# Two transformer blocks on one core: layer norms 0 to 2 applied to what the next two weight chunks give

## The chip, the cores and the metric

One NeuronCore of a Trainium2 chip (trn2), with TensorE (PE), VectorE (DVE), ScalarE (ACT), GpSimd (POOL) and SyncE (SP), which issues most of the DMA transfers. The whole program is one launch. The metric is the device time of a run in microseconds; the kernel before takes 2172.28 us, the median of 3 runs (2170.14 to 2173.66).

## The reference, cut to what matters

A stream x of 512 tokens by 1024 features passes through a first block of two layers (a short convolution mixer, then an attention with forget gates, each followed by an FFN) and a second block, which the change does not touch. Layer norms stand behind each mixer and each FFN of the first block. They are numbered 0 to 3 here: 0 after the convolution mixer, 1 after the first FFN, 2 after the attention, 3 after the second FFN.

```python
def layer_norm(x, g, b):
    xf = x.astype(jnp.float32)
    mu = jnp.mean(xf, axis=-1, keepdims=True)
    var = jnp.mean(jnp.square(xf - mu), axis=-1, keepdims=True)
    return (xf - mu) * lax.rsqrt(var + LN_EPS) * g + b

def modulate(x, shift, scale):
    return x * (1.0 + scale[:, None, :]) + shift[:, None, :]

def swiglu(h, w_gate, w_up, w_down):
    return (jax.nn.silu(h @ w_gate) * (h @ w_up)) @ w_down

for l in range(DEPTH):                       # DEPTH = 2
    sh1, sc1, g1, sh2, sc2, g2 = jnp.split(c_act @ w_ada[l] + b_ada[l], N_MOD, axis=-1)
    h = modulate(x, sh1, sc1)
    y = ...                                  # l = 0: short_conv_mixer; l = 1: forgetting_attention
    x = layer_norm(DEEPNORM_ALPHA * x + g1[:, None, :] * y, ln1_g[l], ln1_b[l])
    h = modulate(x, sh2, sc2)
    y = swiglu(h, ffn_w_gate[l], ffn_w_up[l], ffn_w_down[l])
    x = layer_norm(DEEPNORM_ALPHA * x + g2[:, None, :] * y, ln2_g[l], ln2_b[l])
```

What multiplies the weights after a norm is h = (x - mu) * inv_dev * a + b, where a and b are one number per feature (the norm's gain and bias with the modulation's scale and shift).

## The kernel before, in words

The stream lies in SBUF as eight tiles X[d] of 128 features by 512 tokens. All products run over *chunks* of weights, 256 output columns by 1024 inputs, in one fixed list, the plan; a chunk has an index i in it. SyncE loads chunk after chunk into three raw slots (w_raw 49 to 51). `cut` splits a raw chunk in two parts: ScalarE writes the high part (w_hi 52 or 53, L1223), VectorE the low part (w_lo 54 or 55, L1678). The operands of a product are split in the same way into H_hi and H_lo. A product (`product`, L672, L675, L678) is three matmuls per input tile k and per half of the chunk's columns: high by high, high by low, low by high; that is 48 matmuls of 512 moving columns a chunk. Each half of a chunk fills one PSUM bank; banks 0 to 3 serve in turn, so that chunk i + 2 needs the two banks of chunk i emptied. On ScalarE and VectorE `take(i)` makes both engines cut chunk i + 1 before they empty chunk i.

The engines run each their own program, written out by hand in one function apiece, and each works strictly in its order. They meet at semaphores only (`due` gives the waits, `mark` the marks). Each of the first 48 chunks has a *modulation step* in VectorE's program too (`mod_step`, L1698 and L1702): it adds one fourth of the product of c_act with a slab of w_ada, which SyncE loads in turn with the weights, into mod_acc; the load of step g waits until step g - 2 is done. After every fourth step TensorE sums mod_acc over the partitions in `mod_sum` (L651), at the start of `take`, before the chunk's product.

A layer norm n is spread over the engines. `residual` adds the mixer's or FFN's output to the stream (VectorE, L1817). `ln_mean` (L727 on bank 4) takes a shift from the first two tiles, which ScalarE copies to SBUF and VectorE subtracts (L1773). ScalarE squares each tile (L1249), GpSimd adds up the first six tiles and their squares, and `ln_sums` on TensorE takes the means (L727, bank 6) and the column sums (L705, bank 5) of three parts: GpSimd's total, tile 6 and tile 7. VectorE and ScalarE make 1/deviation of the sums (`ln_root`, L1268), VectorE writes four diagonals (L1754), TensorE spreads them over the partitions into bank 4 (L712). VectorE then centres each tile with the mean and scales it with 1/deviation (L1798), ScalarE makes the high operand (L1243), GpSimd the full operand (L2307) and VectorE the low one (L1748), tile after tile. TensorE's first product after the norm starts with the first of these. Behind norm 0 and norm 2 come the FFN's chunks gate 0, up 0, gate 1, up 1 and so on, whose banks are emptied by ScalarE (silu of the gate) and VectorE (times the up part, L1835); behind norm 1 come four chunks of the queries, copied out by ScalarE (L1232), and after those the product with the forget weights (L793).

## Time and profile before

| | time or busy time | share of the span |
|---|---|---|
| runs (median of 3) | 2172.28 us (2170.14 to 2173.66) | |
| profiled execution | 2170.23 us | |
| its span | 2168.4 us | |
| PE (matmuls) | 2037.1 us, x9877 | 94% |
| PEld (weight loads) | 1670.5 us | 77% |
| DVE | 985.1 us, x1324 | 45% |
| ACT | 684.5 us, x911 | 32% |
| POOL | 340.0 us, x271 | 16% |
| DMA | 237.59 MB, mean 110 GB/s | |

The span runs from the first to the last instruction of the profiled execution; the 1.8 us beyond it belong to the run's time and to no engine. Busy shares are means over the whole program. PE and PEld are the two halves of TensorE: its matmuls, whose listed durations overlap their neighbours', and the loading of stationary operands, which goes on beside them. A group of matmuls with one stationary column can be listed with two entries for each instruction (x8 in the program, x16 in the trace). Times in a timeline are counted from the span's start.

### The profile page before, as it was taken

To read this page: it belongs to the slowest core of one execution; us is meant where nothing else is said; L and a number is where in the kernel's file an instruction comes from. 1 tells how busy PE (TensorE), PEld (TensorE's weight loads), DVE (VectorE), ACT (ScalarE), POOL (GpSimd) and SP (SyncE) were. 2 spreads that over 40 slices of the span, in tenths; PEclk is the share of its full clock that TensorE was granted. 3 is DMA by queue.
4 is the path that set the end of the run, shared out by engine and by line. 5 is a ranking of instruction groups with operands and counts; after the bars stand their busy time and mean duration, and the time that the engine had idled before them with its cause. 6 is when DMAs were issued, how large, how long until landed. Compare 5 with 4: busy or idle time off the path is not lost.

```text
span 2168.4 us, 23984 instructions
## 1 busy us (share of the span) xinstructions
PE 2037.1 (94%) x9877; PEld 1670.5 (77%) x9877; DVE 985.1 (45%) x1324; ACT 684.5 (32%) x911; POOL 340.0 (16%) x271
## 2 busy tenths in 40 slices
PE   4999899999989999989999998998977899999988
PEld 3888788888867777668888877976756788888877
DVE  5656744554553455462232245446465432232243
ACT  2222322122223544332222222445532332222242
POOL 2302421000031210330100032001101201000120
PEclk8999799999999999999999997999978899999999
DMA  8554265655422221123233221421201142232231
GB/s 324 194 194 155 96 215 170 206 207 187 131 90 84 79 98 59 59 60 99 78 114 97 84 91 32 135 88 40 69 20 59 39 126 88 89 115 90 83 99 39
DMA packets 186095, 237.59 MB, mean 110 GB/s; under 512 B 8680, under 2 KB 167154, under 8 KB 185730
## 3 DMA queue, kind: packets, MB, share of 16 engines
q1 hardware_dynamic: 184240, 234.94, 32.9%
q8 instruction: 78, 1.28, 0.3%
q10 hardware_dynamic: 1746, 1.11, 0.2%
q14 instruction: 31, 0.25, 0.0%
HBM read 231.80 MB, written 4.24 MB: 109 GB/s over the span
## 4 chain that ended last, share of the span: by engine, by line
PE 87%; DVE 6%; issue 3%; ACT 2%; POOL 1%; DMA 1%; ACTq 0%; DVEq 0%; POOLq 0%
PE bank L678 22%; PE bank L675 22%; PE bank L672 22%; PE bank L705 2%; DVE w_lo L1678 1%; PE bank L651 1%; PE bank L814 1%; ACT w_hi L1223 1%; PE bank L852 1%; PE bank L876 1%; PE bank L840 1%; PE bank L712 1%; PE bank L880 1%; PE bank L877 1%; PE bank L1120 1%
## 5 line engine op out<-in xcount | busy, mean ns | idle before, releaser
L1678 DVE TENSOR_TENSOR w_lo<-w_raw,w_hi 128x2048 fp32r<-128x2048 f32 (+2 forms) x170 | 369.0, 2171 | 554.7 <-ACT w_hi L1223 543.6
L672 PE MATMUL bank<-operand_hi,w_hi 128*128 128x512 f32 x1464 | 579.4, 396 | 13.8 <-issue 7.8
L675 PE MATMUL bank<-operand_hi,w_lo 128*128 128x512 f32 x1464 | 577.3, 394 | 4.6 <-DVE w_lo L1678 4.6
L678 PE MATMUL bank<-operand_lo,w_hi 128*128 128x512 f32 x1464 | 577.6, 395 | 2.5 <-DVE operand_lo L1748 1.9
L1223 ACT ACTIVATE w_hi<-w_raw 128x2048 fp32r<-128x2048 f32 (+2 forms) x170 | 297.1, 1749 | 275.6 <-PE bank L678 167.3
L672 PEld LDWEIGHTS bank<-operand_hi,w_hi 128*128 128x128 f32 x1464 | 279.5, 191 | 73.5 <-issue 13.7
L678 PEld LDWEIGHTS bank<-operand_lo,w_hi 128*128 128x128 f32 x1464 | 278.9, 190 | 66.3 <-DVE operand_lo L1748 6.1
L675 PEld LDWEIGHTS bank<-operand_hi,w_lo 128*128 128x128 f32 x1464 | 279.4, 191 | 64.8 <-DVE w_lo L1678 6.3
L675 PE MATMUL bank<-hidden_hi,w_lo 128*128 128x512 f32 x664 | 259.7, 391 | 6.6 <-DVE w_lo L1678 6.5
L672 PE MATMUL bank<-hidden_hi,w_hi 128*128 128x512 f32 x664 | 261.3, 393 | 1.6 <-ACT w_hi L1223 1.6
L678 PE MATMUL bank<-hidden_lo,w_hi 128*128 128x512 f32 x640 | 249.6, 390 | 0.0
L2321 POOL TENSOR_TENSOR hidden_lo<-scratch,hidden_hi 128x512 fp32r<-128x512 f32 x76 | 96.9, 1299 | 929.9 <-DVE scratch L1835 810.5
L675 PEld LDWEIGHTS bank<-hidden_hi,w_lo 128*128 128x128 f32 x664 | 125.0, 188 | 35.4 <-DVE w_lo L1678 9.0
L1232 ACT ACTIVATE scratch<-bank 128x512 f32<-128x512 f32 x95 | 56.2, 597 | 300.5 <-PE bank L678 290.6
L1238 ACT ACTIVATE hidden_hi<-scratch 128x512 fp32r<-128x512 f32 x76 | 48.0, 632 | 325.8 <-DVE scratch L1835 286.3
L672 PEld LDWEIGHTS bank<-hidden_hi,w_hi 128*128 128x128 f32 x664 | 124.9, 188 | 29.6 <-ACT w_hi L1223 3.1
L678 PEld LDWEIGHTS bank<-hidden_lo,w_hi 128*128 128x128 f32 x640 | 120.5, 188 | 25.0
L1835 DVE TENSOR_TENSOR scratch<-bank,scratch 128x512 f32<-128x512 f32 x66 | 45.2, 691 | 158.2 <-PE bank L678 158.2
L1702 DVE SCALAR_TENSOR_TENSOR mod_acc<-mod_raw,c_act,mod_acc 128x1024 f32<-128x1024 f32 x87 | 114.3, 1313 | 4.1 <-DMA mod_raw<-in_w_ada_dram 2.3
L1249 ACT ACTIVATE scratch<-stream 128x512 f32<-128x512 f32 x56 | 35.1, 632 | 133.5 <-DVE stream L1773 67.8
L2326 POOL TENSOR_TENSOR scratch<-scratch 128x512 f32<-128x512 f32 x30 | 51.4, 1715 | 54.7 <-ACT scratch L1249 54.4
L1817 DVE SCALAR_TENSOR_TENSOR stream<-bank,modulations,stream 128x512 f32<-128x512 f32 x48 | 35.1, 748 | 52.4 <-PE bank L678 50.9
(340 smaller groups left out, 2286.7 us busy)
## 6 DMA issues: line engine op xcount, KB each, us to landing
mod_raw<-in_w_ada_dram SPq DMA_DIRECT2D x42, 1024.0 KB, 5.8
w_raw<-in_ffn_w_gate_dram SPq DMA_DIRECT2D x22, 1024.0 KB, 5.4
w_raw<-in_ffn_w_up_dram SPq DMA_DIRECT2D x22, 1024.0 KB, 5.4
w_raw<-in_conv_w_in_dram SPq DMA_DIRECT2D x12, 1024.0 KB, 5.2
w_raw<-in_ffn_w_down_dram SPq DMA_DIRECT2D x16, 768.0 KB, 4.4
w_raw<-in_w_in_dram SPq DMA_DIRECT2D x12, 1024.0 KB, 5.4
w_raw<-in_w_gate_dram SPq DMA_DIRECT2D x11, 1024.0 KB, 5.3
w_raw<-in_w_up_dram SPq DMA_DIRECT2D x11, 1024.0 KB, 5.4
```

The source lines that it names most:

```text
L672: e.matmul(bank, wh[:, k, c], hi[k], start=first, stop=False)
L675: e.matmul(bank, wl[:, k, c], hi[k], start=False, stop=False)
L678: ins = e.matmul(bank, wh[:, k, c], lo[k], start=False, stop=stop and last)
L705: ins = e.matmul(bank[:, c0 + i:c0 + i + 1], ap[0:rows_, i * P:(i + 1) * P], cst[0:rows_, C_ONES:C_ONES + 1], start=first and i == 0 and c ...
L1223: e.activation(w_hi[i % 2][:, 0:n], w_raw[i % 3][:, 0:n], ACT.Copy).then_inc(*mark(hi_cut, "hi", i))
L1232: e.activation(dst, bank_at(pos)[:, :], func, scale=scale).then_inc(*mark(act_moved, *event))
L1238: e.activation(dst, src, ACT.Copy).then_inc(*mark(act_operand, *event))
L1678: e.tensor_tensor(w_lo[i % 2][:, 0:n], w_raw[i % 3][:, 0:n], w_hi[i % 2][:, 0:n].bitcast(F32), ALU.subtract).then_inc(*mark(lo_cut, "lo", i))
L1702: e.scalar_tensor_tensor(out=acc[:, :], in0=w, scalar=ck, in1=acc[:, :], op0=ALU.mult, op1=ALU.add).then_inc(*mark(dve_mods, "mod_used" if ...
L1835: e.tensor_tensor(prod_ring[count % 4], bank_at(pos)[:, :], gate_ring[count % 4], ALU.mult).then_inc(*mark(dve_bank, "prod", name, count))
L2321: e.tensor_tensor(dst, full, hi.bitcast(F32), ALU.subtract).then_inc(*mark(pool_operand, *event))
L2326: e.tensor_tensor(dst, a, b, ALU.add).then_inc(*mark(pool_stream, *event))
```

## The change

Before, nothing multiplies weights between the end of a residual and the first normalised operand. After the change the first two chunks behind norms 0, 1 and 2 are multiplied by the *raw* stream: tile d scaled by a alone, neither centred nor divided by the deviation. Since h @ W = inv_dev * (raw @ W) - inv_dev * mu * (a @ W) + b @ W, the outputs are put right afterwards, with two numbers for each output column: the sums a @ W and b @ W. The third and later chunks use the normalised operands as before.

In the parts:

- TensorE: `norm_products` takes the place of `ln_sums` and of the first two products. `norm_rows_of` computes the rows a @ W and b @ W: the stationary operand is norm_w (a and b in high and low part, 4 or 2 columns), the moving one the cut weights (256 columns), 16 matmuls per chunk into bank 7. `norm_columns` turns the rows copied out into columns of bank 5 (4 matmuls). The column sums of the norm are made within the first product, before its last tile, and in one part, as GpSimd adds up all eight tiles for norms 0 to 2. The spread comes behind the second chunk's weight sums. `ln_mean` and `ln_spread` are as before in what they compute.
- ScalarE: in the residual each square is followed by a raw high operand (L1330 after). The chunk that is second behind the norm is cut right after the residual's last product, no longer behind the norm's operands. It copies the rows of sums (L1406) and 1/deviation to SBUF (L1414), cuts the third chunk between root and operands and the fourth behind them. The shift is no longer copied to SBUF.
- VectorE: it subtracts the shift straight from PSUM, makes the raw low operands (x a - H_hi, no GpSimd operand) in the residual, the two low parts of weights at the same places as ScalarE cuts, and mean_dev, minus the mean times 1/deviation. It empties the four banks of the first two chunks: `norm_out` is a multiplication by inv_dev (L1886) and an addition of a-sum times mean_dev (L1889); the bias and the product gate by up, or the bias and the scaling of a query, are a third operation (L1903 for the up part). The first chunk's two banks are emptied behind the third scaled tile, the second chunk's behind the low part of the fourth chunk's weights.
- GpSimd: two more adds of tiles and squares per norm.
- Norm 3 changes only in that its shift comes from PSUM.

```diff
+    def norm_rows_of(n, x):
+        i = NORM_FIRST[n][x]
+        wh, wl = w_tile(i, False), w_tile(i, True)
...
+        for k in range(DT):
+            e.matmul(B[7][0:4, COL:2 * COL], norm_w[:, k, :], wh[:, k, :], start=k == 0, stop=False, skip_group_check=True)
+            ins = e.matmul(B[7][0:2, COL:2 * COL], norm_w[:, k, 0:2], wl[:, k, :], start=False, stop=k == DT - 1, skip_group_check=True)
+        ins.then_inc(*mark(sums_full, "norm_rows_in", n, x))
+    def norm_columns(n, x):
...
+        for b in range(2):
+            c0 = 16 + 4 * x + 2 * b
+            for part in range(2):
+                ins = e.matmul(B[5][:, c0:c0 + 2], norm_rows[:, x * COL + b * P:x * COL + (b + 1) * P], ident[0:4, 2 * part:2 * part + 2],
+                               start=part == 0, stop=part == 1, skip_group_check=True)
+        ins.then_inc(*mark(sums_full, "norm_columns", n, x))
+    def norm_products(n):
+        i, u = NORM_FIRST[n]
+        raw, raw_lo = (lambda k: ("raw", n, k)), (lambda k: ("raw_lo", n, k))
+        take(i)
+        norm_rows_of(n, 0)
+        product(i, H_hi, H_lo, raw, raw_lo, stop=False, order=range(DT - 1))
+        ln_sums(n)
+        product(i, H_hi, H_lo, raw, raw_lo, start=False, order=[DT - 1])
+        take(u)
+        norm_rows_of(n, 1)
+        ln_spread(n)
+        norm_columns(n, 0)
+        product(u, H_hi, H_lo, raw, raw_lo, tiles_of=n)
+        norm_columns(n, 1)
...
     def ln_gather(n, d):
         if d == 2:
             e.preload_act_table_set("sqrt_and_others")
-            for s in due(seen, ("ln_mean", n)):
-                e.wait_ge(*s)
-            e.activation(x_shift, B[4][:, :], ACT.Copy, scale=D / (2 * P)).then_inc(*mark(act_moved, "shift", n))
+            if n < 3:
...
+                e.activation(norm_w[:, :, 0:2], cols[:, 6 * n * DT:(6 * n + 2) * DT].rearrange("p (c k) -> p k c", c=2), ACT.Copy).then_inc(
+                    *mark(act_operand, "norm_w_hi", n))
         for i in range(0 if d == 2 else d, d + 1) if d >= 2 else ():
             dst = x_squares if i == 0 else sq_ring[(i - 1) % 2]
             square(dst, X[i], ("sq", n, i), ("shifted", n, i), sq_free(n, i))
+            if n < 3:
...
+                e.activation(H_hi[i], X[i], ACT.Identity, scale=col_at(n, 0)[:, i:i + 1]).then_inc(*mark(act_operand, "raw", n, i))
...
     def residual(name, parts, n_ln=None, rms=None):
         for c, i in enumerate(where[name]):
             take(i)
+            if n_ln is not None and n_ln < 3 and i == where[name][-1]:
+                cut(i + 2)
...
-    def ln_operand(n, sets=True):
+    def ln_operand(n, gates=None):
+        def rows_moved(x):
+            for s in due(seen, ("norm_rows_in", n, x)):
+                e.wait_ge(*s)
+            e.activation(norm_rows[:, x * COL:(x + 1) * COL], B[7][0:4, COL:2 * COL], ACT.Copy).then_inc(*mark(act_moved, "norm_rows", n, x))
+        rows_moved(0)
         ln_root(n)
-        if sets:
-            for d in range(DT):
-                operand_hi(("h", "ln", n), d, col_at(n, 0), col_at(n, 1), ("normed", n, d), ("ln_cols", n))
-    ln_operand(0)
-    ffn("ffn0", 1)
+        cut(NORM_FIRST[n][1] + 1)
+        rows_moved(1)
...
+        e.activation(inv_dev, B[4][:, :], ACT.Copy).then_inc(*mark(act_moved, "dev_moved", n))
+        for d in range(DT):
+            operand_hi(("h", "ln", n), d, col_at(n, 0), col_at(n, 1), ("normed", n, d), ("ln_cols", n), ("tile_used", n, d))
+            if d == 2 and gates is not None:
+                for b in range(2):
...
+                    e.activation(gate_ring[b], gate_ring[b], ACT.Silu, bias=norm_b(0, b)).then_inc(*mark(act_curve, "gate", gates, b))
+        cut(NORM_FIRST[n][1] + 2)
...
-            for s in due(seen, ("shift", n), ("x_added", name, i), ("ln_pair", n)):
-                e.wait_ge(*s)
-            e.tensor_tensor(X[i], X[i], x_shift, ALU.subtract).then_inc(*mark(dve_stream, "shifted", n, i))
...
+            e.scalar_tensor_tensor(out=X[i], in0=B[4][:, :], scalar=-D / (2.0 * P), in1=X[i], op0=ALU.mult, op1=ALU.add).then_inc(
+                *mark(dve_stream, "shifted", n, i))
+        if d == 2 and n < 3:
...
+            e.tensor_tensor(norm_w[:, :, 2:4], cols[:, 6 * n * DT:(6 * n + 2) * DT].rearrange("p (c k) -> p k c", c=2),
+                            norm_w[:, :, 0:2].bitcast(F32), ALU.subtract).then_inc(*mark(dve_operand, "norm_w", n))
+        for i in range(0 if d == 3 else d - 1, d + 1) if d >= 3 and d % 2 and n < 3 else ():
...
+            e.scalar_tensor_tensor(out=H_lo[i], in0=X[i], scalar=col_at(n, 0)[:, i:i + 1], in1=H_hi[i].bitcast(F32), op0=ALU.mult,
+                                   op1=ALU.subtract).then_inc(*mark(dve_operand, "raw_lo", n, i))
...
+    def norm_out(n, x, b, dst, event):
+        pos = place_of[NORM_FIRST[n][x]] + b
+        for s in due(seen, ("full", pos), ("dev_moved", n), ("ln_sums", n)):
+            e.wait_ge(*s)
+        e.tensor_tensor(dst, bank_at(pos)[:, :], inv_dev, ALU.mult).then_inc(*mark(dve_bank, "emptied", pos))
...
+        e.scalar_tensor_tensor(out=dst, in0=mean_dev, scalar=norm_a(x, b), in1=dst, op0=ALU.mult, op1=ALU.add).then_inc(
+            *mark(dve_stream, *event))
+    def norm_ups(n, name):
+        norm_moved(n, 1)
+        for b in range(2):
+            norm_out(n, 1, b, prod_ring[b], ("up_in", name, b))
...
+            e.scalar_tensor_tensor(out=prod_ring[b], in0=prod_ring[b], scalar=norm_b(1, b), in1=gate_ring[b], op0=ALU.add,
+                                   op1=ALU.mult).then_inc(*mark(dve_bank, "prod", name, b))
...
+        if n < 3:
+            cut(NORM_FIRST[n][1] + 1)
...
+            e.scalar_tensor_tensor(out=mean_dev, in0=B[6][:, :], scalar=-1.0, in1=inv_dev, op0=ALU.mult, op1=ALU.mult).then_inc(
+                *mark(dve_stream, "mean_dev", n))
         for d in range(DT):
...
             if d + 3 < DT:
                 centre(d + 3)
             if d > 0 and n < 3:
-                operand_lo(("hlo", "ln", n), d - 1, ("ln", n))
+                operand_lo(("hlo", "ln", n), d - 1, ("ln", n), ln_full, ("tile_used", n, d - 1))
+            if d == 2 and n < 3:
+                if n == 1:
+                    norm_queries(n, 0)
+                else:
+                    norm_gates(n, f"ffn{n // 2}")
         if n < 3:
-            operand_lo(("hlo", "ln", n), DT - 1, ("ln", n))
+            operand_lo(("hlo", "ln", n), DT - 1, ("ln", n), ln_full, ("tile_used", n, DT - 1))
+            cut(NORM_FIRST[n][1] + 2)
+            if n == 1:
+                norm_queries(n, 1)
+            else:
+                norm_ups(n, f"ffn{n // 2}")
...
+        if n_ln is not None and n_ln < 3:
+            cut(where[name][-1] + 2)
```

Three places show how the rows move. First TensorE behind the last product of conv_out (norm 0). w_hi_52 and w_lo_54 hold the weights of the first chunk behind the norm, w_hi_53 and w_lo_55 those of the second, mod_acc_67 is an accumulator of modulation steps. Before:

```order
L678 MATMUL bank<-hidden_lo,w_hi_53 128x512
L727 MATMUL bank<-scratch,constants 128x512
L705 MATMUL bank<-constants,scratch 128x1 x8
L727 MATMUL bank<-stream,constants 128x512
L705 MATMUL bank<-constants,stream 128x1 x4
L705 MATMUL bank<-constants,scratch 128x1 x4
L727 MATMUL bank<-stream,constants 128x512
L705 MATMUL bank<-constants,stream 128x1 x4
L705 MATMUL bank<-constants,scratch 128x1 x4
L712 MATMUL bank<-diagonals,constants 128x128 x4
L651 MATMUL bank<-constants,mod_acc_67 128x1 x8
L672 MATMUL bank<-operand_hi,w_hi_52 128x512
```

After, from the same product on:

```order
L691 MATMUL bank<-hidden_lo,w_hi_53 128x512
L663 MATMUL bank<-constants,mod_acc_67 128x1 x8
L764 MATMUL bank<-w_hi_52,norm_weights 4x256
L765 MATMUL bank<-w_lo_54,norm_weights 2x256
L764 MATMUL bank<-w_hi_52,norm_weights 4x256
L765 MATMUL bank<-w_lo_54,norm_weights 2x256
```

The eight pairs of weight sums are followed by the raw product. Behind its last tile:

```order
L765 MATMUL bank<-w_lo_55,norm_weights 2x256
L764 MATMUL bank<-w_hi_53,norm_weights 4x256
L765 MATMUL bank<-w_lo_55,norm_weights 2x256
L764 MATMUL bank<-w_hi_53,norm_weights 4x256
L765 MATMUL bank<-w_lo_55,norm_weights 2x256
L729 MATMUL bank<-diagonals,constants 128x128 x4
L775 MATMUL bank<-constants,scratch 128x2 x4
L685 MATMUL bank<-operand_hi,w_hi_53 128x512
```

The modulation's sum (L651 before, L663 after) stood behind the spread and now stands first behind the residual's product; the weight sums follow it, the column sums have gone into the first product, and the spread (L712 before, L729 after) is directly ahead of the second.

Second ScalarE at norm 1. hidden_scratch is what the queries are copied to. Before:

```order
L1223 ACTIVATE w_hi_52<-w_raw_49 128x2048
L1249 ACTIVATE scratch<-stream 128x512 x2
L1268 ACTIVATE stats<-stats 128x4
L1243 ACTIVATE operand_hi<-stream,columns 128x512 x8
L1342 DMA scratch<-in_w_f_dram 128x8x16
L1345 DMA scratch<-in_constants_dram 128x512
L1223 ACTIVATE w_hi_53<-w_raw_50 128x2048
L1232 ACTIVATE hidden_scratch<-bank 128x512 x2
```

After:

```order
L1283 ACTIVATE w_hi_52<-w_raw_49 128x2048
L1283 ACTIVATE w_hi_53<-w_raw_50 128x2048
L1309 ACTIVATE scratch<-stream 128x512
L1330 ACTIVATE operand_hi<-stream,columns 128x512
L1309 ACTIVATE scratch<-stream 128x512
L1330 ACTIVATE operand_hi<-stream,columns 128x512
L1406 ACTIVATE scratch<-bank 4x256
L1335 ACTIVATE stats<-stats 128x4
L1283 ACTIVATE w_hi_52<-w_raw_51 128x2048
L1406 ACTIVATE scratch<-bank 4x256
L1414 ACTIVATE hidden_scratch<-bank 128x512
L1303 ACTIVATE operand_hi<-stream,columns 128x512 x8
```

The cut of the second chunk (w_hi_53 from w_raw_50) stood behind the eight operands and two DMA issues; it now stands ahead of the last two squares. Third and fourth chunk are cut before and behind the operands.

Third VectorE behind the last low operands of norm 0, up to the chunk that needs mod_acc_66 summed. Before:

```order
L1748 TENSOR_TENSOR operand_lo<-scratch,operand_hi 128x512 x2
L1678 TENSOR_TENSOR w_lo_55<-w_raw_51,w_hi_53 128x2048
L1698 TENSOR_SCALAR mod_acc_66<-mod_raw_64,c_act 128x1024
L1702 SCALAR_TENSOR_TENSOR mod_acc_66<-mod_raw_64,c_act,mod_acc_66 128x1024
L1686 TENSOR_TENSOR modulations<-bank,vectors 128x8
L1678 TENSOR_TENSOR w_lo_54<-w_raw_49,w_hi_52 128x2048
L1702 SCALAR_TENSOR_TENSOR mod_acc_66<-mod_raw_65,c_act,mod_acc_66 128x1024 x2
L1835 TENSOR_TENSOR scratch<-bank,scratch 128x512 x2
L1678 TENSOR_TENSOR w_lo_55<-w_raw_50,w_hi_53 128x2048
L1702 SCALAR_TENSOR_TENSOR mod_acc_66<-mod_raw_64,c_act,mod_acc_66 128x1024 x2
L1678 TENSOR_TENSOR w_lo_54<-w_raw_51,w_hi_52 128x2048
```

After:

```order
L1767 TENSOR_TENSOR w_lo_55<-w_raw_50,w_hi_53 128x2048
L1879 COPY stats<-bank 128x4
L1886 TENSOR_TENSOR scratch<-bank,hidden_scratch 128x512
L1889 SCALAR_TENSOR_TENSOR scratch<-hidden_scratch,stats,scratch 128x512
L1903 SCALAR_TENSOR_TENSOR scratch<-scratch,stats 128x512
L1886 TENSOR_TENSOR scratch<-bank,hidden_scratch 128x512
L1889 SCALAR_TENSOR_TENSOR scratch<-hidden_scratch,stats,scratch 128x512
L1903 SCALAR_TENSOR_TENSOR scratch<-scratch,stats 128x512
L1787 TENSOR_SCALAR mod_acc_66<-mod_raw_64,c_act 128x1024
L1791 SCALAR_TENSOR_TENSOR mod_acc_66<-mod_raw_64,c_act,mod_acc_66 128x1024
L1775 TENSOR_TENSOR modulations<-bank,vectors 128x8
L1791 SCALAR_TENSOR_TENSOR mod_acc_66<-mod_raw_65,c_act,mod_acc_66 128x1024 x2
```

The low parts of weights have moved ahead of the modulation steps, which stood one between each two of them and now come in a block behind the emptying of the second chunk's banks. The last row, the low part for the fifth chunk, comes after it in both.

## Rows read from the trace of the kernel before

**Rows 1.** The page's chain that ended last: shares of the span by engine.
```profile
PE 87%; DVE 6%; issue 3%; ACT 2%; POOL 1%; DMA 1%; ACTq 0%; DVEq 0%; POOLq 0%
```

**Rows 2.** TensorE's timeline: start, us, line, operation, shape, count, [idle before <- releaser].
```profile
267.31 0.39 PE L672 MATMUL bank<-operand_hi,w_hi 128*128 128x512 f32 x1
...
278.20 0.39 PE L672 MATMUL bank<-operand_hi,w_hi 128*128 128x512 f32 x1
```

**Rows 3.** TensorE's timeline at norm 0.
```profile
227.80 1.02 PE L727 MATMUL bank<-scratch,constants 128*128 128x512 f32 x2
...
246.82 2.08 PE L712 MATMUL bank<-diagonals,constants 128*128 128x128 f32 x8 [2.44 <-DVE diagonals L1754]
248.69 3.41 PE L651 MATMUL bank<-constants,mod_acc 128*128 128x1 f32 x16
251.97 0.77 PE L672 MATMUL bank<-operand_hi,w_hi 128*128 128x512 f32 x1
```

**Rows 4.** TensorE's timeline at norm 1, to the forget product.
```profile
633.04 1.02 PE L727 MATMUL bank<-scratch,constants 128*128 128x512 f32 x2
...
647.21 0.77 PE L672 MATMUL bank<-operand_hi,w_hi 128*128 128x512 f32 x1 [1.67 <-issue]
...
663.81 0.50 PE L672 MATMUL bank<-operand_hi,w_hi 128*128 128x512 f32 x1 [2.00 <-ACT w_hi L1223]
666.20 0.66 PE L675 MATMUL bank<-operand_hi,w_lo 128*128 128x512 f32 x1 [1.89 <-DVE w_lo L1678]
...
701.97 0.47 PE L793 MATMUL bank<-operand_hi,forget_w_hi 128*128 128x512 f32 x1 [1.43 <-issue]
```

**Rows 5.** TensorE's timeline at norm 2.
```profile
926.23 1.02 PE L727 MATMUL bank<-scratch,constants 128*128 128x512 f32 x2
...
957.46 0.50 PE L675 MATMUL bank<-operand_hi,w_lo 128*128 128x512 f32 x1 [1.35 <-DVE w_lo L1678]
```

**Rows 6.** Windows: us, busy (x) of PE, PEld, DVE, ACT, POOL; PEclk; DMA share; GB/s.
```profile
238.00:244.00 6.00, 6.00 (x23) 4.97 (x24) 0.00 (x0) 0.00 (x0) 0.00 (x0) 0.50 0.00 0
252.00:257.00 5.00, 5.00 (x13) 3.93 (x14) 5.00 (x9) 1.69 (x3) 1.53 (x2) 0.52 0.01 3
...
632.00:640.00 8.00, 8.00 (x53) 6.37 (x51) 4.11 (x14) 1.26 (x2) 0.00 (x0) 1.00 0.40 130
```

**Rows 7.** TensorE's timeline, a product of 256 columns.
```profile
721.66 0.28 PE L697 MATMUL bank<-w_hi,operand_hi 128*128 128x256 f32 x1
721.78 0.28 PE L698 MATMUL bank<-w_lo,operand_hi 128*128 128x256 f32 x1
```

**Rows 8.** VectorE's timeline around norm 0 and in the first FFN.
```profile
226.79 3.23 DVE L1678 TENSOR_TENSOR w_lo<-w_raw,w_hi 128x2048 fp32r<-128x2048 f32 x1 [2.58 <-ACT w_hi L1223]
229.95 2.59 DVE L1702 SCALAR_TENSOR_TENSOR mod_acc<-mod_raw,c_act,mod_acc 128x1024 f32<-128x1024 f32 x2
...
264.39 2.29 DVE L1678 TENSOR_TENSOR w_lo<-w_raw,w_hi 128x2048 fp32r<-128x2048 f32 x1
...
271.61 3.34 DVE L1702 SCALAR_TENSOR_TENSOR mod_acc<-mod_raw,c_act,mod_acc 128x1024 f32<-128x1024 f32 x2
```

**Rows 9.** VectorE's groups: shapes, count | busy us, mean ns | idle before <- releaser.
```profile
L1817 DVE SCALAR_TENSOR_TENSOR stream<-bank,modulations,stream 128x512 f32<-128x512 f32 x48 | 35.1, 748 | 52.4 <-PE bank L678 50.9 <-PE bank L880 1.5
L1748 DVE TENSOR_TENSOR operand_lo<-scratch,operand_hi 128x512 fp32r<-128x512 f32 x40 | 32.1, 804 | 18.5 <-POOL scratch L2307 10.8 <-ACT operand_hi L1243 7.4
...
L1798 DVE TENSOR_TENSOR stream<-stream,bank 128x512 f32<-128x512 f32 x32 | 21.5, 677 | 3.9 <-PE bank L712 3.9
```

**Rows 10.** ScalarE's timeline at norm 1.
```profile
661.85 1.91 ACT L1223 ACTIVATE w_hi<-w_raw 128x2048 fp32r<-128x2048 f32 x1 [2.72 <-PE bank L678]
```

**Rows 11.** ScalarE's groups by line.
```profile
L1243 ACT ACTIVATE operand_hi<-stream,columns 128x512 fp32r<-128x512 f32 x32 | 25.3, 812 | 32.2 <-DVE stream L1798 32.2
```

**Rows 12.** The page's DMA issues: shape, count, KB each, median us to landing.
```profile
mod_raw<-in_w_ada_dram SPq DMA_DIRECT2D x42, 1024.0 KB, 5.8
```

**Rows 13.** TensorE's timeline ahead of the fifth chunk behind norm 0.
```profile
299.29 1.84 PE L651 MATMUL bank<-constants,mod_acc 128*128 128x1 f32 x16
```

141 lines of the change are left out of this document (102 added, 39 removed).

## The prediction

> **What bounds the kernel now.** I read the page's chain of waits first [rows 1]: 87% of it lies on TensorE, the rest on engines it waits for, so a part of the program is worth what it takes from, or adds to, TensorE's row of products. Then TensorE's timeline at each norm the change touches. In steady products two starts 48 matmuls apart lie 10.89 us apart [rows 2], 0.227 us each: one chunk of weights takes 10.9 us, although the listed duration of a matmul is 0.39 us. The matmuls overlap, so "busy" hides losses here and starts must be read instead.
>
> Norm 0: the last product of conv_out ends at 227.8, the first of ffn0_gate0 starts at 251.97 [rows 3]; between them are column sums, a wait of 2.44 us for the diagonals, and the sums of a modulation (3.41 us). Norm 1: 633.04 to 647.21, then two more waits (2.00 and 1.89 us) for the second chunk's weights; the forget product starts at 701.97 [rows 4]. Norm 2 is the same from 926.23 on, with one wait of 1.35 us for the second chunk's low part [rows 5]. The clock: in 238 to 244 the granted clock is 0.50 (1.2 GHz), after some 10 us without a product; at norm 1 it is still 1.00 (2.4 GHz) at 632 to 640, and in 252 to 257 it is 0.52 with only 13 matmuls in 5 us [rows 6]. Each return thus costs about 12 matmuls at 0.43 instead of 0.23 us, 2.4 us.
>
> **What the change does to a norm.** Call A the moment the column sums are complete. Ahead of A TensorE now has work. Price of the added matmuls: a part of the weight sums is 16 matmuls of 256 moving columns and 4 or 2 stationary ones, of which no row exists. The nearest is the product with 256 moving and 128 stationary columns, whose starts lie 0.12 us apart [rows 7]; from below 0.115 (1.84 us for 16 recorded one-column matmuls [rows 13]), from above the 0.227 of rows 2. I take 0.12: 1.9 us a part. The transposing matmuls (4, recorded as 8) cost 8 x 0.115 = 0.9 us a part, the spread 8 x 0.13 = 1.05 at full clock (half of the 2.08 of rows 3).
> To A: weight sums 1.9 + seven eighths of chunk 1 (42 x 0.227 = 9.5) + one part of column sums instead of three (two matmuls of the mean, listed 1.02 [rows 3], of which 0.16 overlaps, and 16 of one column, 1.84 [rows 13]: 2.7) = 14.1 us after the residual's last product. The two raw tiles 6 and 7, their squares and GpSimd's four adds need some 7 us from there and are hidden behind the 11.4 us of weight sums and product; should that cover go, each us late is one us.
> From A on TensorE: last eighth 1.4, second weight sums 1.9, spread 1.05, columns 0.9, chunk 2 10.9, columns 0.9, chunk 3 10.9 = 28.0; then chunk 4 wants chunk 2's banks.
> From A on VectorE, which must empty them: statistics, root and diagonals 2.4 (the wait in rows 3) and two centrings 1.2; low part of chunk 3's weights 2.3 [rows 8]; the mean times the deviation 0.75; the chain of eight tiles with 8 scalings and 5 centrings at a spacing of 0.6 (listed 0.68) and 8 low parts at 0.8 to 0.9 [rows 9], with its waits 14.9; chunk 1's two banks 2.9 (per bank one 0.6, one 0.75 [rows 9]). That is 24.5. ScalarE cuts chunk 4 when its last operand is out (25.1), VectorE's low part is ready at 27.4; copy 0.1, then bank 1: 0.6 + 0.78 + 0.75, bank 2: 0.6. The second bank is free at A + 30.3, so TensorE waits some 1.9 us in two pieces and ends chunk 4 at A + 40.5. This is the new wait that replaces the old ones: VectorE's queue, not the norm's arithmetic. Raw operands also delay ScalarE's cut inside the residual (four more scalings of 0.81 us [rows 11], partly within waits for GpSimd): 0.2 us at norms 0 and 1, 0.9 at norm 2, whose weights were just in time.
>
> **Norm 1.** 633.04 + 0.2 + 14.1 + 40.5 = 687.8; with the 1.4 us ahead of the forget product 689.3, against 701.97. That is 12.7 gained, some 5.5 of it because the weights of chunk 2 are cut right after the residual (at 661.85 before [rows 10], behind eight operands and two DMA issues), the rest from the norm. I take 12.3, 0.4 for small waits in the query path. The cut waits for its transfer too, which was issued long before. The gate weights' DMA behind GpSimd's clearing has some 15 us of cover until the third query chunk's weights are cut; then it would hold ScalarE.
> **Norm 2.** 926.23 + 0.9 + 14.1 + 40.5 = 981.7. Before, chunk 2 ran from 957.46 with 47 matmuls left (10.7) and two chunks followed (21.8): 989.9. Gain 8.2.
> **Norm 0** is another case, because TensorE must do sums of modulations there. The first is now ahead of all: it waits for a step that ended at 229.95 + 2.59 = 232.5 [rows 8] and was hidden behind the norm. So TensorE idles from 227.8 to 232.7, and by rows 6 the clock is then at 1.2 GHz: 3.4 for the sums, 3.8 for weight sums, 9.5 plus up to 2.4 for the product, 2.7: A = 253.5 (252.1 to 254.5). Chunk 4 ends at 294.0. But VectorE comes out of the norm at A + 31.8 and owes three modulation steps ahead of chunk 5's low part (order of VectorE): 1.1 + 1.67 us to A + 34.6 (half of 3.34 beside GpSimd's stream [rows 8]); that step releases SyncE's transfer of the step after next, 5.8 us to land [rows 12], A + 40.4; its two halves 3.0, the low part 2.3, the next step 2.6: A + 48.3 = 301.8. Only then can TensorE do the sums ahead of chunk 5, which it began at 299.29 [rows 13]: 2.5 late, 1.6 more for the sums at half clock, 2.4 for the products after them. Norm 0 loses 6.5 us.
> Norm 3 only takes its shift straight from PSUM; a copy of ScalarE goes that others hid behind products: nothing.
>
> **Sum.** 12.3 + 8.2 - 6.5 = 14.0 us. The profiled execution took 2170.23 us (span 2168.4): 2156.2. It stands 2.05 below the median 2172.28, on whose scale I forecast 2158.
>
> **Rivals.**
> - The clock drops at each new wait. For it: at norm 1 the two waits before 666.20 were followed by matmuls listed at 0.66 [rows 4], and I estimate eight of them 0.2 us longer each, 1.6 us; against it: after the 1.35 us of rows 5 the first is listed at 0.50 only. Three times 1.6: 2163. The Trainium skill (TensorE: Matmul & The Clock Gate, "A second HAM failure mode: psum-queue depth-cycling") says that pauses on PSUM banks between groups of matmuls make the clock swing between its levels; norm 1's rows agree, norm 2's do not.
> - The weight sums cost 0.227 a matmul. Against it rows 7; then 1.7 us ahead of A and 1.0 behind it (the slack of the deviation's copy is 0.7), 2.7 a norm: 2166.
> - Norm 0 has no modulation wait, because VectorE's steps find their data and places earlier. For it: their sums ran without a wait at 299.29 [rows 13]; against it the order of VectorE. Chunk 5 would start at 294.0, 5.3 early: 11.8 better, 2146.
> - Slower: VectorE's debt. Place: between A and the release of chunk 2's second bank. GpSimd's adds stretched a low part of weights from 2.29 to 3.23 us [rows 8]; if all of that stretch of the queue met it (two weight parts +1.9, eight low parts +0.35 each, six bank operations +0.3 each) VectorE is 6.5 us late and the clock drops as well, 8.5 a norm, 25 in all: 2183. It decides from 6.2 us a norm. Against it: GpSimd idles until its operands, and the chain of rows 9 was measured beside them. The Trainium skill (SBUF — State Buffer, "SBUF: two separate sides") holds that a VectorE instruction with two SBUF inputs and a GpSimd one lock each other out for the whole instruction; the two durations in rows 8 agree, and the new bias, mean and raw operations are of that kind.
> - The gain is eaten without a sign: half of that debt, 4.3 us a norm, gives 2171, no change.
>
> **Chances.** Forecast 0.51, clock 0.18, dear weight sums 0.10, norm 0 free 0.08, slower 0.07, no change 0.06. About 0.2% (4.3 us) is what a measurement of this kernel can tell from no change. Faster is below 2167.9: 0.51 + 0.18 + 0.10 + 0.08 = 0.87, less 0.01 for the tail of the dear sums: 0.86; same 0.07; slower 0.07. The range 2147 to 2170 leaves out the slow end and most of norm 0 free; it holds the bounds of A and of the added matmuls.
>
> **What would show it.** Right: one wait at the start of chunk 4 of each norm, named after VectorE's bank operations; no slow matmul between the residual and chunk 4 at norms 1 and 2; at norm 0 an idle stretch of 5 us ahead of the weight sums and one of 7 us ahead of chunk 5, both released by the modulation's accumulation. Wrong: weight sums spaced well over 0.12 us, a wait for raw operands or column sums, the third chunk held by low parts, or an unmoved distance from 633.04 to the forget product.

## The result, and the profile of the changed kernel

The changed kernel takes 2162.94 us, the median of 4 runs (2161.66 to 2164.43), against 2172.95 for the kernel before (4 runs, 2170.14 to 2173.66): 0.9953 of its time, 95% interval 0.9937 to 0.9969. That is 10.0 us faster, where 14.0 was forecast; the time lies within the stated range. It also lies on the 2163 that the prediction gave to the rival of the clock, so the time alone can't tell the two apart; the timeline has to. The profiled execution took 2161.66 us, its span 2159.9.

The page's busy times, to be held against the table of before:

```profile
span 2159.9 us, 24207 instructions
PE 2026.9 (94%) x9913; PEld 1663.5 (77%) x9913; DVE 1037.0 (48%) x1388; ACT 698.2 (32%) x939; POOL 361.6 (17%) x283
```

VectorE has 52 us more to do and GpSimd 22, TensorE's share is what it was. Such shares don't tell where 8.5 us of span went; TensorE's timeline does. Its rows are start, duration, line, shape and, in brackets, the idle time before with its releaser, as in [rows 2 to 5]. Here it is for the changed kernel at norm 0, in norm 1's residual, at norm 1, in norm 2's residual, at norm 2 and in norm 3's residual:

```profile
219.12 0.50 PE L688 MATMUL bank<-hidden_hi,w_lo 128*128 128x512 f32 x1 [1.97 <-DVE w_lo L1767]
...
233.89 2.89 PE L663 MATMUL bank<-constants,mod_acc 128*128 128x1 f32 x16 [3.82 <-DVE mod_acc L1791]
...
251.11 1.84 PE L722 MATMUL bank<-constants,scratch 128*128 128x1 f32 x16
...
255.66 0.28 PE L764 MATMUL bank<-w_hi,norm_weights 128*4 128x256 f32 x1
255.88 0.28 PE L764 MATMUL bank<-w_hi,norm_weights 128*4 128x256 f32 x1
...
283.63 0.50 PE L685 MATMUL bank<-operand_hi,w_hi 128*128 128x512 f32 x1 [1.61 <-DVE scratch L1886]
...
302.66 3.57 PE L663 MATMUL bank<-constants,mod_acc 128*128 128x1 f32 x16 [8.54 <-DVE mod_acc L1791]
...
351.47 1.84 PE L663 MATMUL bank<-constants,mod_acc 128*128 128x1 f32 x16
...
622.49 0.79 PE L688 MATMUL bank<-hidden_hi,w_lo 128*128 128x512 f32 x1 [5.14 <-DVE w_lo L1767]
...
645.40 0.28 PE L764 MATMUL bank<-w_hi,norm_weights 128*4 128x256 f32 x1
...
657.69 1.84 PE L722 MATMUL bank<-constants,scratch 128*128 128x1 f32 x16
...
688.68 0.47 PE L685 MATMUL bank<-operand_hi,w_hi 128*128 128x512 f32 x1 [0.76 <-DVE hidden_scratch L1886]
690.98 0.50 PE L685 MATMUL bank<-operand_hi,w_hi 128*128 128x512 f32 x1 [1.36 <-DVE hidden_scratch L1886]
702.92 0.47 PE L853 MATMUL bank<-operand_hi,forget_w_hi 128*128 128x512 f32 x1 [1.43 <-issue]
...
903.63 0.77 PE L688 MATMUL bank<-hidden_hi,w_lo 128*128 128x512 f32 x1 [1.52 <-DVE w_lo L1767]
917.24 0.50 PE L688 MATMUL bank<-hidden_hi,w_lo 128*128 128x512 f32 x1 [0.80 <-DVE w_lo L1767]
928.04 0.28 PE L764 MATMUL bank<-w_hi,norm_weights 128*4 128x256 f32 x1
...
973.13 0.50 PE L685 MATMUL bank<-operand_hi,w_hi 128*128 128x512 f32 x1 [1.88 <-DVE scratch L1886]
...
1271.79 1.02 PE L735 MATMUL bank<-scratch,constants 128*128 128x512 f32 x2
1280.67 0.50 PE L688 MATMUL bank<-hidden_hi,w_lo 128*128 128x512 f32 x1 [0.79 <-DVE w_lo L1767]
1300.98 1.02 PE L745 MATMUL bank<-scratch,constants 128*128 128x512 f32 x2
```

The waits of the kernel before in the residuals of norms 1, 2 and 3:

```profile
610.76 0.50 PE L672 MATMUL bank<-hidden_hi,w_hi 128*128 128x512 f32 x1 [0.51 <-ACT w_hi L1223]
612.71 0.50 PE L675 MATMUL bank<-hidden_hi,w_lo 128*128 128x512 f32 x1 [1.45 <-DVE w_lo L1678]
...
904.22 0.49 PE L675 MATMUL bank<-hidden_hi,w_lo 128*128 128x512 f32 x1 [1.52 <-DVE w_lo L1678]
...
1278.35 1.02 PE L718 MATMUL bank<-scratch,constants 128*128 128x512 f32 x2
1286.73 0.50 PE L672 MATMUL bank<-hidden_hi,w_hi 128*128 128x512 f32 x1 [0.51 <-ACT w_hi L1223]
1288.68 0.50 PE L675 MATMUL bank<-hidden_hi,w_lo 128*128 128x512 f32 x1 [1.45 <-DVE w_lo L1678]
```

Put beside the same landmarks of before, some of them [rows 3 to 5, 13], this gives the ledger. The mean of a norm is its L735 (L718 before), which stands inside the residual. The last row of the changed kernel's fence is the mean that starts norm 3's column sums, which stood at 1308.98; from there on both programs are alike but for the shift.

| stretch on TensorE | before ends | after ends | change |
|---|---|---|---|
| start to the mean of norm 0 | 204.61 | 204.98 | +0.4 |
| to the sum of modulations ahead of the ninth chunk behind norm 0 | 344.65 | 351.47 | +6.4 |
| rest of the first FFN, to its last sum of modulations | 586.93 | 593.75 | 0.0 |
| to the end of norm 1's residual | 633.04 | 645.40 | +5.5 |
| norm 1, to the forget product | 701.97 | 702.92 | -11.4 |
| queries, keys, attention, to the mean of norm 2 | 901.34 | 900.75 | -1.5 |
| to the end of norm 2's residual | 926.23 | 928.04 | +2.4 |
| norm 2 and second FFN, to the mean of norm 3 | 1278.35 | 1271.79 | -8.4 |
| to the end of norm 3's residual | 1308.98 | 1300.98 | -1.4 |
| to the end of the span | 2168.4 | 2159.9 | -0.5 |

Norms 1 and 2 gave 19.8 us and norm 3's residual 1.4; norm 0 took 6.4, 1.7 of it in its residual (a wait of 1.97 for 0.23), and the residuals ahead of norms 1 and 2 took 7.9. Of the 5.5 at norm 1, 3.2 are longer waiting (5.14 against 0.51 + 1.45) and the rest slow matmuls behind it: the granted clock is 0.50 from 622.5 to 626. At norm 2 a wait of 0.80 looks too short for a loss of 2.4. But behind the wait of 1.52, which both kernels have, the clock is at 1.2 GHz in this profile (0.77 listed at 903.63, 0.49 before), so TensorE comes later to the low part that it lacks; in two experiments below (small_adds and norm0_old) the clock does not fall there, the wait is 2.43 and 2.39, and the product goes on at the same 16.5 us behind the mean. So all of the 2.4 is the late low part. The 1.5 us in the attention are the clock's, not the change's: the windows of both (us, busy time of PE, PEld, DVE, ACT, POOL, then the granted clock) show 0.72 before and 1.00 after in the same part of the program. The kernel before:

```profile
826.00:832.00 6.00, 5.88 (x25) 3.71 (x25) 3.31 (x13) 1.63 (x6) 1.08 (x1) 0.72 0.79 264
```

The changed kernel:

```profile
826.00:832.00 6.00, 5.43 (x31) 3.90 (x32) 4.30 (x15) 2.20 (x8) 2.04 (x2) 1.00 0.82 255
```

The loss ahead of norm 1 is seen in VectorE's timeline of the changed kernel:

```profile
613.65 0.69 DVE L1862 SCALAR_TENSOR_TENSOR stream<-bank,stream 128x512 f32<-128x512 f32 x1
614.26 6.77 DVE L1872 SCALAR_TENSOR_TENSOR operand_lo<-stream,columns,operand_hi 128x512 fp32r<-128x512 f32 x4
620.96 2.88 DVE L1767 TENSOR_TENSOR w_lo<-w_raw,w_hi 128x1280 fp32r<-128x1280 f32 x2
...
633.69 0.75 DVE L1872 SCALAR_TENSOR_TENSOR operand_lo<-stream,columns,operand_hi 128x512 fp32r<-128x512 f32 x1
```

Four raw low parts (L1872) stand ahead of the low part of the weights for which TensorE waits 5.14 us. They take 1.69 us each, and 0.75 where GpSimd is idle (633.69). GpSimd's timeline shows what lies beside them:

```profile
614.13 1.30 POOL L2486 TENSOR_TENSOR scratch<-scratch,stream 128x512 f32<-128x512 f32 x1
615.39 1.75 POOL L2486 TENSOR_TENSOR scratch<-scratch 128x512 f32<-128x512 f32 x1
617.10 1.71 POOL L2486 TENSOR_TENSOR scratch<-scratch,stream 128x512 f32<-128x512 f32 x1
618.77 1.71 POOL L2486 TENSOR_TENSOR scratch<-scratch 128x512 f32<-128x512 f32 x1
```

### The profile page after: what moved, and what is told of

It is laid out like the page before. It is cut to its first block, busy times and chain, and to the rows that moved or that the text cites. A ratio compares the mean times of both kernels' runs of the same rounds, so it can differ in the third digit from the quotient of the medians.

```text
span 2159.9 us, 24207 instructions
## 1 busy us (share of the span) xinstructions
PE 2026.9 (94%) x9913; PEld 1663.5 (77%) x9913; DVE 1037.0 (48%) x1388; ACT 698.2 (32%) x939; POOL 361.6 (17%) x283
## 4 chain that ended last, share of the span: by engine, by line
PE 49%; DVE 4%; issue 1%; ACT 1%; POOL 0%; DVEq 0%; POOLq 0%; ACTq 0%
PE bank L691 12%; PE bank L688 12%; PE bank L685 12%; PE bank L722 2%; PE bank L1180 1%; PE bank L1083 1%; PE bank L1112 1%; PE bank L1176 1%; PE bank L1116 1%; PE bank L1115 1%; PE bank L1103 0%; PE bank L729 0%; DVE w_lo L1767 0%; PE bank L1088 0%; DVE scratch L2374 0%
## 5 line engine op out<-in xcount | busy, mean ns | idle before, releaser
L1767 DVE TENSOR_TENSOR w_lo<-w_raw,w_hi 128x2048 fp32r<-128x2048 f32 (+2 forms) x170 | 367.7, 2163 | 514.6 <-ACT w_hi L1283 503.2
L685 PE MATMUL bank<-operand_hi,w_hi 128*128 128x512 f32 x1464 | 577.6, 395 | 14.1 <-issue 4.5
L2486 POOL TENSOR_TENSOR scratch<-scratch 128x512 f32<-128x512 f32 x36 | 62.1, 1724 | 55.5 <-ACT scratch L1309 55.2
```

Of the source, the lines that this page charges most:

```text
L685: e.matmul(bank, wh[:, k, c], hi[k], start=first, stop=False)
L1767: e.tensor_tensor(w_lo[i % 2][:, 0:n], w_raw[i % 3][:, 0:n], w_hi[i % 2][:, 0:n].bitcast(F32), ALU.subtract).then_inc(*mark(lo_cut, "lo", i))
L2486: e.tensor_tensor(dst, a, b, ALU.add).then_inc(*mark(pool_stream, *event))
```

## The experiments

Run times scatter more than the stages do: the stretch behind norm 3's first sums, the same work in all kernels here, took between 858.9 and 866.3 us in these profiles, at granted clocks that differ. Ahead of it two things scatter as well: the mean of norm 0 comes between 203.2 and 205.0, and behind a wait the clock falls in one profile and not in the next, which costs 1.5 to 1.6 us each time. So each run is judged by two numbers, its median with the interval of its ratio, and the start of norm 3's first column sum in its profile (1308.98 before, 1300.98 after). The kernel before had medians of 2172.4, 2172.55 and 2171.74 us beside the three sets of four kernels.

### Low parts behind the weights

```diff
-                for i in ...:                  # in ln_gather, VectorE: e.scalar_tensor_tensor(out=H_lo[i], ...)
+            def raw_low(n, d): ...             # the same instructions
 for c, i in enumerate(where[name]):            # in residual, VectorE
     take(i)
+    raw_low(n_ln, late)                        # and once more behind the last cut
```

> The changed kernel, with one edit on VectorE: in the residuals ahead of norms 0 to 2 the low parts of the raw operands are made behind the low part of the next chunk's weights, no longer ahead of it. Theory (VectorE's queue): four raw low parts took 6.77 us beside GpSimd's adds and held the weights' low part, for which TensorE waited 5.14 us in norm 1's residual (1.97 at norm 0, 0.80 at norm 2). Then the 5.14 falls to 1.5 to 2.5 (the high part, cut until 616.8, and 2.2 for the low one), the 0.80 vanishes, and the time falls by 3 to 7 us, to about 2158. Rival (ScalarE: four more scalings delay the high part of the weights, and that is what TensorE lacks): the wait stays near 5 us and the time within 1 us of 2162.9.

Measured: 2157.45 us, ratio 0.9924 (0.9896 to 0.9951); norm 3's sums at 1297.60. TensorE's row in norm 1's residual:

```profile
618.52 0.50 PE L688 MATMUL bank<-hidden_hi,w_lo 128*128 128x512 f32 x1 [1.98 <-DVE w_lo L1767]
```

VectorE's timeline there:

```profile
616.09 2.38 DVE L1767 TENSOR_TENSOR w_lo<-w_raw,w_hi 128x1280 fp32r<-128x1280 f32 x1 [2.56 <-ACT w_hi L1283]
618.39 3.75 DVE L1874 SCALAR_TENSOR_TENSOR operand_lo<-stream,columns,operand_hi 128x512 fp32r<-128x512 f32 x4
```

The wait fell from 5.14 to 1.98, so VectorE's queue was its cause; what is left is ScalarE's (VectorE waits 2.56 us for the high part), and is no more than the 0.51 + 1.45 of the kernel before. The wait of 0.80 ahead of norm 2 is gone, but one of 1.03 us for the first chunk's weights came in its place. The same four low parts take 3.75 us where they meet less of GpSimd. Of the gain of 5.5 us in the median only 3.4 are there at norm 3. The residuals gave 5.1 at norm 1 and 1.5 at norm 2; norms 1 and 2 then took 1.5 us more each, since the clock fell behind a wait that the changed kernel has too. At the fourth chunk of norm 1, where the changed kernel lists 0.50 behind its 1.36:

```profile
685.08 0.79 PE L685 MATMUL bank<-operand_hi,w_hi 128*128 128x512 f32 x1 [1.37 <-DVE hidden_scratch L1888]
```

### GpSimd's adds made short

```diff
+                if len(event) == 3 and event[1] == 1 and event[0] in ("total", "sq_added"):
+                    dst, a, b = dst[:, 0:8], a[:, 0:8], b[:, 0:8]
                 e.tensor_tensor(dst, a, b, ALU.add)
```

> The changed kernel with GpSimd's adds of norm 1 (tiles and squares) done on 8 of 512 columns each: the sums of norm 1 are not those of the reference, all waits and instructions stay. Theory (GpSimd's adds and VectorE's raw low parts stretch each other): the four raw low parts in norm 1's residual take 0.75 us each, 3.0 in place of 6.77, the two low parts of weights behind them 1.49 each, and TensorE's wait of 5.14 us there falls to 1 to 1.6 us. Rival (the raw low parts are long because they wait for ScalarE's high parts, one after the other): they still take 6 us or more and the wait stays above 4.5 us.

Measured: one run, 2156.5 us. VectorE's timeline in norm 1's residual:

```profile
611.27 2.89 DVE L1872 SCALAR_TENSOR_TENSOR operand_lo<-stream,columns,operand_hi 128x512 fp32r<-128x512 f32 x4
614.64 3.11 DVE L1767 TENSOR_TENSOR w_lo<-w_raw,w_hi 128x1280 fp32r<-128x1280 f32 x2 [0.48 <-ACT w_hi L1283]
```

TensorE's wait there:

```profile
616.19 0.50 PE L688 MATMUL bank<-hidden_hi,w_lo 128*128 128x512 f32 x1 [1.10 <-DVE w_lo L1767]
```

With nothing but GpSimd's adds shortened, the four low parts took 2.89 in place of 6.77 us and the wait went to 1.10. Of the 5.14 us some 4 are thus the two engines' contention, and 1.1 are left to the place in the queue and to ScalarE. As the kernel before waits 1.96 us here, the four low parts at 0.72 us each cost nothing that shows in this run; the loss came with GpSimd's adds beside them. The kernel leaves out 504 of the 512 columns of norm 1's sums and is of use only for this question; its residual at norm 2, where the adds are whole, waits 2.43 us.

### The early cut alone

```diff
             def ln_operand(n, sets=True):      # ScalarE, kernel before
+                if sets:
+                    cut((where["ffn0_up0"][0], where["fox_q"][1], where["ffn1_up0"][0])[n])
                 ln_root(n)
             def normalise(n):                  # VectorE
+                if n < 3:
+                    cut((where["ffn0_up0"][0], where["fox_q"][1], where["ffn1_up0"][0])[n])
```

> The kernel before, with one part of the change alone: the weights of the second chunk behind norms 0, 1 and 2 are cut (ScalarE and VectorE) right behind the residual, ahead of the norm's root and operands. Theory (part of the gain is the early cut and not the raw products): the waits of 2.00 and 1.89 us and the slow matmuls behind them at norm 1 go (5.5 us) and the 1.35 us at norm 2: 2165.5 to 2167. Rival (the cut only takes the place of other work that the norm then waits for, as the low part of 2.3 us stands ahead of the statistics on VectorE): 2171 to 2174.

Measured: 2163.56 us (8 runs, 2162.91 to 2166.86), ratio 0.9958 (0.9942 to 0.9973); norm 3's sums at 1301.71. In TensorE's timeline both waits of [rows 4] behind 647.21 are gone and the forget product comes 62.85 us after the residual instead of 68.93:

```profile
632.80 1.02 PE L727 MATMUL bank<-scratch,constants 128*128 128x512 f32 x2
643.23 2.08 PE L712 MATMUL bank<-diagonals,constants 128*128 128x128 f32 x8 [2.44 <-DVE diagonals L1756]
646.98 0.77 PE L672 MATMUL bank<-operand_hi,w_hi 128*128 128x512 f32 x1 [1.67 <-issue]
648.69 0.79 PE L678 MATMUL bank<-operand_lo,w_hi 128*128 128x512 f32 x1 [0.52 <-DVE operand_lo L1750]
695.65 0.47 PE L793 MATMUL bank<-operand_hi,forget_w_hi 128*128 128x512 f32 x1 [1.43 <-issue]
```

So two inserted cuts, without any raw product, bring 8.8 us of the 10.0, more than I expected: 6.1 at norm 1 where 5.5 were forecast, 1.0 at norm 0 where nothing was, and 2.6 at norm 2, up to the mean of norm 3, where the forecast had its wait of 1.35. Of these, 1.6 were lost again in norm 3's residual, where the clock fell behind the wait of 1.45 that the kernel before has too (its next matmuls are listed at 0.40):

```profile
1281.30 0.63 PE L672 MATMUL bank<-hidden_hi,w_hi 128*128 128x512 f32 x1
```

The changed kernel can't be told from this one by its time. This does not say that the raw products bring nothing: it says that as they were placed their gain was spent in the residuals and at norm 0. From the residual's end to the forget product the changed kernel is 5.3 us faster than this one (57.52 against 62.85), and from norm 2 to the mean of norm 3 it is 5.8 (343.75 against 349.55).

### Norm 0 as before

The edit leaves norm 0 its three-part sums, its operands and its first two products, and keeps the raw path for `n in (1, 2)`. VectorE still subtracts norm 0's shift straight from PSUM.

> The changed kernel with norm 0 as in the kernel before, so that raw products stand behind norms 1 and 2 only. Theory (norm 0 costs 6.8 us in place of giving, counted from the sum of modulations at 344.65 before and 351.47 after): the second and third sums of modulations come at the times of the kernel before within 1 us, norms 1 and 2 keep what they do in the changed kernel (57.5 us from the first weight sums to the forget product, the same waits), and the time is 2155 to 2157.5. Rival (what norm 0 loses is given back behind it, as the weights are fetched and cut ahead while TensorE waits): the stretch from there to norm 1's residual gets longer by as much, 2161 to 2163.5.

Measured: 2160.15 us (2153.1 to 2163.1), ratio 0.9932 (0.9907 to 0.9956), norm 3's sums at 1295.43, 5.6 ahead of the changed kernel. The sums of modulations stand at 297.32 and 342.69, so norm 0's loss is gone, but they are 2.0 us ahead of [rows 13] and of 344.65, and the forecast was within 1 us. Of that 1.6 is a wait: TensorE waits 1.86 us for the second part of norm 0's sums, where it waited 3.49 before, and what differs there is the shift from PSUM. Against this norm 0 the raw products cost 8.6 us and not 6.4. The median fell by 2.8 us only and lies between the two forecasts; norms 1 and 2 did not keep what they do: the clock fell behind the wait of 1.35 at norm 1 and behind the 2.39 in norm 2's residual, 1.6 us each. The time therefore decides nothing here, the stage at norm 0 does.

### The sum of modulations behind the first raw product

```diff
-                take(i)
                 norm_rows_of(n, 0)
                 product(i, ..., order=range(DT - 1))
                 ln_sums(n)
                 product(i, ..., order=[DT - 1])
+                for s in due(seen, ("norm_rows", n, 0)):
+                    e.wait_ge(*s)
+                take(i)
                 take(u)
```

> The changed kernel, with the sum of modulations at norm 0 on TensorE moved from ahead of the first weight sums to behind the first raw product. Theory (the sum's place costs what norm 0 loses first): the idle 3.82 us ahead of it and the half clock behind it go; TensorE then waits about 1 us for GpSimd's adds (the last ended at 243.4) and has the column sums done at 245 instead of 252.95; VectorE's three steps come 6 to 7.5 us earlier too, so the second wait of 8.54 us keeps its length but ends 6 to 7 us earlier. Time 2156 to 2157. Rival (VectorE's debt of modulation steps is bound by SyncE's transfers, not by the norm's end): the second wait grows by what the first one gave, and the time stays at 2161 to 2163.

Measured: 2154.15 us, ratio 0.9905 (0.9873 to 0.9937), norm 3's sums at 1292.90.

```profile
243.25 1.84 PE L722 MATMUL bank<-constants,scratch 128*128 128x1 f32 x16
246.42 1.84 PE L663 MATMUL bank<-constants,mod_acc 128*128 128x1 f32 x16
...
276.54 0.50 PE L685 MATMUL bank<-operand_hi,w_hi 128*128 128x512 f32 x1 [0.68 <-DVE scratch L1888]
294.62 3.58 PE L663 MATMUL bank<-constants,mod_acc 128*128 128x1 f32 x16 [7.59 <-DVE mod_acc L1793]
```

The column sums are done at 245.1 instead of 252.95, and the second wait nearly keeps its size (7.59 for 8.54) and ends 8.0 us earlier: VectorE's row of steps hangs on the end of the norm, as the theory had it. The place of one sum of 1.84 us was worth 8.1 us at norm 3's sums and 8.8 in the medians, some 2 more than forecast; 7.5 of the 8.1 lie behind norm 0's mean, the rest ahead of the edit.

### The second raw chunk's banks emptied earlier

```diff
                 if n < 3:
+                    for b in range(2):
+                        norm_empty(n, 1, b, Q[2 + b] if n == 1 else prod_ring[b])   # the product with inv_dev alone
                     operand_lo(("hlo", "ln", n), DT - 1, ...)
                     cut(NORM_FIRST[n][1] + 2)
```

> The changed kernel, with the two multiplications that empty the second raw chunk's banks put ahead of the last low operand of each norm on VectorE, so ahead of the fourth chunk's low part of weights. Theory (the new wait at the fourth chunk is VectorE's queue): the waits of 1.61 us at norm 0, 0.76 and 1.36 at norm 1, 1.88 at norm 2 go; a wait of 0 to 0.8 us for the low part may come in their place. At norm 0 nothing is gained, as TensorE waits for the modulation's steps behind it. Gain 2 to 4 us: 2159 to 2161. Rival (the low part of the weights is late in its turn by the whole 1.4 us of the two multiplications): no change, 2162 to 2163.5.

Measured: 2157.84 us (5 runs, 2151.71 to 2161.51), ratio 0.9923 (0.9898 to 0.9948), norm 3's sums at 1293.40. All four waits named L1886 are gone and nothing took their place. The 7.6 us at norm 3's sums are more than the 2 to 4 forecast: 2.7 at norm 1, 2.2 at norm 2 and 2.1 at norm 0, while 1.2 were there ahead of norm 0's mean, where nothing was edited. That norm 0 gained is against my expectation: VectorE began the modulation's steps at 282.58 instead of 285.34, 1.6 us earlier counted from the mean.

### The edits together, and a way on

> The changed kernel with three edits together: VectorE makes the raw low parts of tiles 0 to 5 behind the next chunk's low part of weights (those of tiles 6 and 7 stay where they are), TensorE's sum of modulations at norm 0 stands behind the first raw product, and the second raw chunk's banks are emptied ahead of the last low operand. Up to the first column sums of norm 3 the three alone came 3.4, 8.1 and 7.6 us ahead of the changed kernel (1297.60, 1292.90, 1293.40 against 1300.98). Theory (they are three separate waits, but at norm 0 all of them end in the wait for the modulation's steps, so the gains there overlap): 14 to 17 us ahead there, time 2146 to 2150. Rival (they add up in full, 19 us): 2142 to 2145. Second rival (one wait in three places): not over 9 us ahead, 2153 or more.

Measured: 2145.97 us, ratio 0.9881 (0.9857 to 0.9904), norm 3's sums at 1283.05, 17.9 us ahead of the changed kernel. The three edits alone sum to 19.0, so they seem to add, but the stages say otherwise. From norm 0's mean to the sum ahead of the ninth chunk the three alone gave 0.5, 7.5 and 2.1 us and together 7.5, not 10.1: the overlap at norm 0 that the theory named is there. What hid it is that the single runs were measured short elsewhere, above all the first, which had lost 3.0 us at norms 1 and 2 to the clock.

```diff
+                if n == 0:                     # head of normalise, VectorE
+                    for g in (24,):
+                        mod_step(g, False)     # without its addition; skipped in its old place
+                        early.add(g)
```

> The three edits of the run before with a fourth: one of the modulation steps that VectorE has behind norm 0 (step 24) is done ahead of the norm's statistics, where VectorE has nothing to do until TensorE's column sums (10.7 us in the changed kernel, some 2.9 with the sum of modulations later). Theory (the wait of 7 to 8.5 us ahead of the fifth chunk is VectorE's row of three steps and SyncE's transfers that wait for them): that wait falls by 2.6 to 5 us, 2142 to 2147. Rival (the step holds the column sums' reader by as much as it gives, or its slab has not landed): within 1 us of the run before.

Measured: 2142.85 us, ratio 0.9864 (0.9842 to 0.9887). The wait ahead of the fifth chunk went from 6.32 to 4.43 us, less than forecast.

```diff
-                if g % 4 == 0 and 2 <= g // 4 - 1 < len(SEGS):
+                if g % 4 == (1 if g >= 24 else 0) and 2 <= g // 4 - 1 < len(SEGS):    # VectorE's addition likewise
```

> The kernel of the run and_step_early with one more edit: from the sum at norm 0 on, TensorE's sums of modulations and VectorE's additions stand one chunk later each (behind the first product after the fourth step, no longer ahead of it). Theory (the wait of 4.43 us ahead of the fifth chunk is for the steps, and the fifth chunk's product can go ahead of them): a wait of 0.5 to 1.5 us for the low part of the fifth chunk's weights is left, the half clock behind it goes, 3.5 to 6 us. Time 2137 to 2139.5. Rival (VectorE is late as a whole, and the sixth chunk then waits as long): 2141.5 to 2144.

Measured: 2134.10 us (2130.13 to 2134.8), ratio 0.9816 (0.9801 to 0.9831), norm 3's sums at 1273.42. That is faster than the forecast of 2137 to 2139.5: from norm 0's mean to norm 1's the gain is 6.7 us. The wait ahead of the fifth chunk is gone altogether. TensorE's timeline has one idle time of over 0.5 us between 215 and 600 us, for the first chunk's weights:

```profile
229.48 0.37 PE L764 MATMUL bank<-w_hi,norm_weights 128*4 128x256 f32 x1 [3.41 <-issue]
```

This is the fastest kernel of the study, 1.8% under the kernel before and 28.8 us under the changed one.

```diff
-                    if n_ln is not None and n_ln < 3 and i == where[name][-1]:
+                    if n_ln is not None and n_ln < 3 and c % parts == parts - 1:
                         cut(i + 2)             # ScalarE, in residual
```

> The kernel of the run and_step_early with one more edit: in the residuals ahead of norms 0 to 2 ScalarE cuts the next chunk's high part ahead of the two squares and two scalings, no longer behind them. Theory (the waits left there, 3.40 us ahead of norm 0's weight sums, 1.97 in norm 1's residual, 1.03 ahead of norm 2's weight sums, are ScalarE's row: high part behind squares and raw operands, and the low part behind it): all three fall under 0.5 us, and up to the first column sums of norm 3 TensorE is 4 to 7 us ahead of that run (1280.9). Time 2136 to 2140. Rival (squares and raw operands come late in their turn, and the column sums wait for GpSimd): the waits only move to behind the first raw product, 2141 to 2144.

Measured: 2143.75 us, ratio 0.9864 (0.9848 to 0.988), norm 3's sums at 1280.84 against 1280.93: no gain. Of the three waits those ahead of the weight sums fell to 0.32 and to nothing, the one in norm 1's residual to 0.80 only, and the two residuals behind norm 0 took 3.6 and 1.2 us less (1.6 of the 3.6 are the clock's, which had fallen there in the run and_step_early). Norm 0 took 5.8 more. There TensorE's timeline shows the rival, GpSimd's adds late behind the first raw product:

```profile
240.69 1.13 PE L745 MATMUL bank<-scratch,constants 128*128 128x512 f32 x2 [1.53 <-POOL scratch L2510]
243.96 1.86 PE L722 MATMUL bank<-constants,scratch 128*128 128x1 f32 x8 [1.36 <-POOL scratch L2510]
296.44 3.57 PE L663 MATMUL bank<-constants,mod_acc 128*128 128x1 f32 x16 [4.24 <-DVE mod_acc L1795]
```

> The kernel of the run and_step_early with both edits, ScalarE's cuts ahead of the squares and the sums of modulations one chunk later. Both theories hold and the waits lie apart: gains add, 2131 to 2136. If at norm 0 the earlier start only brings TensorE sooner to VectorE's row of steps: 2136 to 2139.

Measured: 2134.81 us (2131.25 to 2140.55), ratio 0.9826 (0.9806 to 0.9846): by its median no faster than without the cuts ahead. Its profile has norm 3's sums at 1269.19, 4.2 us earlier than that run's, although norm 0's mean came 1.7 later. By stages the cuts give 5.6 us on top of the later sums (1.6 of it the clock's again), by the median nothing; what they are worth stays open.

> The kernel before, without raw products, with the early cut of the run cut_early and the cuts ahead of the squares in the residuals. It tells what the raw products are worth beside well placed cuts. Theory (of the changed kernel's gain most is the early cut; the raw products pay only once VectorE's row is put in order): the waits of 0.51 and 1.45 us in norm 1's residual go, the norms' own gaps stay, 2160 to 2163, some 20 us and more above the best kernel with raw products. Rival (the raw products bring nothing that better placed cuts don't): within 5 us of the runs with all edits.

Measured: 2162.51 us (6 runs), ratio 0.9961 (0.9947 to 0.9975). The 1.45 us in norm 1's residual did not go (1.52), and at norm 0 TensorE now waits 2.75 us for GpSimd, so half of the theory missed. The kernel without raw products stays 28.4 us above the best one with them, but the 28.4 are not all theirs. The best kernel also has its sums of modulations one chunk later and one step early, and no run gave the plain kernel these moves. They act ahead of norm 1; behind it the two kernels can be compared by stage. From the end of norm 1's residual to the forget product the best kernel takes 54.83 us against 62.85 here, from norm 2 to norm 3's mean 341.49 against 349.59: 8.0 and 8.1 us are the raw products' with their banks emptied early. How the 9.6 us between the means of norms 0 and 1 divide between raw products and moved sums is not shown.

## Why the prediction was right, and where not

- **What bounds the kernel**: right. Every change of time is found in TensorE's row of starts; busy shares told nothing.
- **Price of the added matmuls**: right. Weight sums start 0.11 us apart (two L764 rows, one L765 between, 0.22), so 0.12 was near and the rival of 0.227 falls. From the residual's end to the completed column sums 14.1 us were forecast and 14.1 measured at norm 1 (645.40 to 659.53).
- **VectorE's queue as the new wait**: right in place and nearly in size. Forecast 1.9 us in two pieces at the fourth chunk (the A + 40.5 holds only 1.6 of them); measured 0.76 and 1.36 at norm 1, 1.61 at norm 0, 1.88 at norm 2. The second bank was free at A + 31.5 at norm 1 where 30.3 was forecast. The run with the banks emptied earlier removed the waits. Norm 1 from the residual's end to the forget product took 57.5 us against 56.1 forecast, and norm 2 gave 8.4 where 9.1 stood ahead of the residual's 0.9.
- **The early cut**: right in kind, 5.5 us forecast and 6.1 measured by itself at norm 1. I had not seen that norm 0 has such a wait too (0.86 us ahead of the second chunk's low part), which gave 1.0.
- **Norm 0**: right in kind, and by luck so close. Forecast 6.5 us lost, with the second sum at 301.8; measured 6.4 and 302.66. The two waits were forecast at 5 and 7 us and were 3.82 and 8.54; the first was shorter since the residual had itself ended late, its own wait being 1.7 longer than before. The step that it waits for ended 1.2 us later than forecast (233.89 for 232.7), and what follows up to A took 19.1 us for 20.8: two misses that cancel.
- **Norm 3**: wrong. "a copy of ScalarE goes that others hid behind products: nothing". Its residual gave 1.4 us; the waits of 0.51 and 1.45 there became one of 0.79. That the missing copy is the cause is argued from the edit, no run tests it alone.
- **The residuals, the step that failed**: "Raw operands also delay ScalarE's cut inside the residual (...): 0.2 us at norms 0 and 1, 0.9 at norm 2". Measured 5.5 at norm 1, 2.4 at norm 2 and a wait of 1.97 in place of 0.23 at norm 0. The step priced ScalarE's four scalings and left out VectorE's four low parts, which stand in the same place ahead of the weights' low part, and GpSimd's adds beside them. At 0.75 us each the low parts are 3.0, beside the adds 6.8. Beyond what was forecast that is 5.3 + 1.5 = 6.8 us. Norms 1 and 2 gave 1.1 and 0.7 us less than forecast and the start took 0.4; against this stand 1.4 from norm 3's residual, 1.5 from the clock in the attention, 0.5 at the end and 0.1 at norm 0. Together this is the gap of 5.5 between the 14.0 and the 8.5 us of the two spans.
- **Rivals**. That the clock drops at each new wait, whose 2163 is the time that was measured: not in this profile. After the new waits of 0.76 to 1.97 us the next matmuls are listed at 0.47 to 0.50 and no slow ones follow; after 5.14, 3.82 and 8.54 us it fell (0.79 listed at 622.49, 3.57 for a sum that takes 1.84), and also after the old wait of 1.52 at 903.63. Its price of 1.6 us was right wherever the clock did fall in the other profiles, and whether it falls behind a wait of 1.35 to 2.43 us differs between profiles of nearly the same rows. That norm 0 has no modulation wait: no. VectorE's debt beside GpSimd: its mechanism is what happened, but in the residual and not behind the column sums, where I had looked for it; there the low parts kept 0.7 to 1.0 us.

The contention bears on a rule of the Trainium skill (SBUF — State Buffer, "SBUF: two separate sides"): a VectorE instruction with two SBUF inputs and a GpSimd one that reads SBUF hold the shared ports in turn, each for its whole duration. One low part (0.72) and one add (1.3) in turn would be 2.0 us a pair; the trace has 1.7. The rule gives the kind of the effect and somewhat too much of it, and it would have led to the missed term had I applied it to the instructions ahead of the residual's end as I did to those behind it.

## What to carry to other kernels

When work is moved forward into a stage that was in balance, write down for each engine what now stands ahead of the item that the bounding engine waits for, and price it at its duration beside GpSimd, not alone. Before a reformulation is credited, take its incidental moves by themselves: here two earlier cuts had nearly the whole gain, and the reformulation's own 5.3 and 5.8 us at norms 1 and 2 were spent elsewhere until the small things around it (one sum, two bank multiplications, six low parts) were put where nobody waits for them. A sum that TensorE makes of another engine's result was best put behind the next product and not ahead of it: twice in this kernel that gave about 7 us.

## What was not expected of the hardware

The same instructions ran at different granted clocks from one profile to the next, 0.72 and 1.00 in the same 6 us of attention, and the stretch behind norm 3's first sums took 858.9 to 866.3 us for the same work; a single profiled time can hide or feign 5 us here. Stage distances are better, but not free of it: behind the same wait of 1.52 us in norm 2's residual the granted clock was 1.00 before (904 to 907) and 0.50 in the changed kernel, and each such fall moves a stage by 1.6 us unless a later wait takes it up. And a wait that is removed on TensorE (3.40 us ahead of norm 0's weight sums, down to under 0.5) brought nothing at norm 0: TensorE then waited 2.9 us for GpSimd, whose last add (1.3 us where VectorE is idle) took 3.3.
